# Two-layer streaming encoder on eight cores: the embedding stages reordered, the last one worked by 512 rows, the norm sums held back three blocks

### Which function is being tuned?

```python
for i in range(DEPTH):                                      # two layers
    h = rmsnorm(x, g_mix[i])
    ...                                                     # two token mixers give y
    x = x + y @ w_out[i]                                    # mixer projection
    hf = rmsnorm(x, g_ffn[i])
    up = causal_dwconv(hf @ w_up[i], ffn_conv_w[i], ffn_conv_b[i])
    x = x + (silu(up[..., :D_FF]) * up[..., D_FF:]) @ w_down[i]   # down projection
    # per-layer input embedding
    gate = sigmoid(rmsnorm(x, g_ple[i]) @ w_ple_gate[i])
    x = x + gate * (p[i] @ w_ple_proj[i])
return rmsnorm(x, g_final)                                  # x is 2048 x 1024 on each core
```

### Which lines change?

In an embedding stage the first block's gate is applied before `flush`, so the previous stage's root comes behind it on ScalarE; for the first half this block's sigmoid is written as a tanh. The square of a block is issued behind the next block's sigmoid, and its sums two blocks behind. The last embedding stage (layer 1, second half) has a function of its own, `ple_last`: 16 blocks of 512 rows, six one-bank PSUM tiles, a root for each half of the rows, and 24 of the 32 output tiles emitted between blocks. In the mixer's output projection and the down projection the sums come three blocks behind instead of one. Two of the four row roots are used where they lie in SBUF and no longer go through DRAM. The scaling stream runs in six steps instead of seven, and ahead of the tap building where the two are woven together.

```diff
         class Acc:
-            def __init__(self, hf, keep=False, base=NSCR, lag=1):
-                self.hf, self.keep, self.base, self.lag = hf, keep, base, lag
+            def __init__(self, hf, base=NSCR, rsb=NSCR + 4096, lag=3, late=False, direct=False):
+                self.hf, self.rsb, self.lag, self.late, self.direct = hf, rsb, lag, late, direct
                 self.sq = [AR(base + i * 2048, 2048, BF16, "asq%d" % i) for i in range(lag + 1)]
                 self.b = bank2[3]
                 self.n = 0
 
             def square(self, oc):
                 xk = xs[oc][self.hf]
-                act(self.sq[oc % (self.lag + 1)], self.sq[oc % (self.lag + 1)].ap, xk, xk.ap, AF.Square)
+                q_ = self.sq[oc % (self.lag + 1)]
+                act(q_, q_.ap, xk, xk.ap, AF.Square)
 
             def sums(self):
                 oc = self.n
                 self.n += 1
+                q_ = self.sq[oc % (self.lag + 1)]
                 for t_ in range(2):
                     sl = slice(t_ * 512, (t_ + 1) * 512)
-                    mm(self.b, self.b.ap[:, sl], ones, ones.ap, self.sq[oc % (self.lag + 1)], self.sq[oc % (self.lag + 1)].ap[:, sl], oc == 0, oc == 7, t_ == 1)
+                    mm(self.b, self.b.ap[:, sl], ones, ones.ap, q_, q_.ap[:, sl], oc == 0, oc == 7, t_ == 1)
 
             def step(self, oc):
                 if oc >= self.lag:
                     self.sums()
-                self.square(oc)
+                if not self.late:
+                    self.square(oc)
+                elif oc > 0:
+                    self.square(oc - 1)
+                    if oc == 7:
+                        self.square(7)
 
             def finish(self):
                 while self.n < 8:
                     self.sums()
-                rs = AR(self.base + 2048 * (self.lag + 1), 4096, F32, "ars")
+                rs = AR(self.rsb, 4096, F32, "ars")
                 act(rs, rs.ap, self.b, self.b.ap, AF.Ln, bias=EPS, scale=1.0 / D)
                 act(rs, rs.ap, rs, rs.ap, AF.Exp, scale=-0.5)
                 self.rs = rs
-                if not self.keep:
+                if not self.direct:
                     d_ = rs_t[self.hf]
                     P.dma("sp", lambda e: e.dma_start(out=d_.ap, in_=rs.ap[0:1, :]), out_t=d_, in_t=rs)
 
@@ -570,12 +577,12 @@
             P.dma("sp", lambda e: e.dma_start(out=rs2.ap, in_=d_.ap.to_broadcast([128, T])), out_t=rs2, in_t=d_)
             return rs2
 
-        def scale_steps(l, hf, gcol, dst):
-            rs2 = load_rs(hf)
+        def scale_steps(l, hf, gcol, dst, acc=None):
+            rs2 = load_rs(hf) if acc is None else acc[0].rs
             yield
             n = 0
-            for i in range(7):
-                for _ in range(3 if i < 2 else 2):
+            for i in range(6):
+                for _ in range(3 if i < 4 else 2):
                     t_, kc = n // 8, n % 8
...
@@ -616,11 +623,12 @@
         def taps_ahead(l, side):
             ring_ = [AR(53280 + i * 2304, 2304, BF16, "tap%d" % i) for i in range(4)]
             for g in range(NG):
+                if g % 2 == 0:
+                    next(side, None)
                 d = ring_[g % 4]
                 build_taps(l, g, d, "dve")
                 P.dma("sp", lambda e, d=d, g=g: e.dma_start(out=dg_t[l][g].ap, in_=d.ap), out_t=dg_t[l][g], in_t=d)
                 if g % 2 == 1:
-                    next(side, None)
                     yield
 
         def kview(st, k, ncol):
@@ -1035,7 +1043,7 @@
...
-            acc = Acc(hf, base=57344 if l == 0 and hf == 0 else NSCR)
+            acc = Acc(hf, 57344, 61440) if l == 0 and hf == 0 else Acc(hf)
...
-            acc = Acc(hf)
+            acc = Acc(hf, direct=hf == 1)
             pend.append(acc.finish)
+            faccs[hf] = acc
             if hf == 1:
...
-            first = pg_mm(0)
-            flush()
             sg2 = [AR(i * 4096, 4096, F32, "psg%d" % i) for i in range(2)]
             tp2 = [AR(8192 + i * 4096, 4096, F32, "ptp%d" % i) for i in range(2)]
-            acc = Acc(hf, l == n_layers - 1 and hf == 1, 32768, 2)
-            pend.append(acc.finish)
-            accs.append(acc)
-            for oc in range(8):
+
+            def gated(oc, pg, pp):
                 sg, tp = sg2[oc % 2], tp2[oc % 2]
-                pg, pp = first if oc == 0 else pg_mm(oc)
+                if oc == 0 and hf == 0:
+                    act(sg, sg.ap, pg, pg.ap, AF.Tanh, scale=0.5)
+                    stt(tp, tp.ap, sg, sg.ap, 1.0, pp, pp.ap, ALU.add, ALU.mult)
+                    stt(xs[oc][hf], xs[oc][hf].ap, tp, tp.ap, 0.5, xs[oc][hf], xs[oc][hf].ap, ALU.mult, ALU.add)
+                    return
                 act(sg, sg.ap, pg, pg.ap, AF.Sigmoid)
                 tt(tp, tp.ap, sg, sg.ap, pp, pp.ap, ALU.mult)
                 tt(xs[oc][hf], xs[oc][hf].ap, tp, tp.ap, xs[oc][hf], xs[oc][hf].ap, ALU.add)
+
+            gated(0, *pg_mm(0))
+            flush()
+            acc = Acc(hf, *((32768, 38912) if hf == 0 else (67584, 73728)), lag=2, late=True, direct=hf == 0)
+            pend.append(acc.finish)
+            paccs[hf] = acc
+            for oc in range(8):
+                if oc > 0:
+                    gated(oc, *pg_mm(oc))
                 acc.step(oc)
                 if oc % 4 == 3:
                     wrel(W["pg%d" % (oc // 4)])
                     wrel(W["pp%d" % (oc // 4)])
                 yield
 
-        accs = []
+        faccs = {}
+        paccs = {}
         out_tiles = []
 
-        def final_emit(hf, n, o, rs):
+        class Side:
+            def __init__(self, cls, key):
+                self.cls, self.key = cls, key
+
+            def __getitem__(self, i):
+                return self.cls[self.key]
+
+        def ple_last(l, W, h, pbt, pbv):
+            set_banks(range(6), ())
+            wgs = [wtile(W["pg%d" % i]) for i in range(2)]
+            wps = [wtile(W["pp%d" % i]) for i in range(2)]
+            sg3 = [AR(i * 2048, 2048, F32, "lsg%d" % i) for i in range(4)]
+            tp3 = [AR(8192 + i * 2048, 2048, F32, "ltp%d" % i) for i in range(4)]
+            sq3 = [AR(73728 + i * 1024, 1024, BF16, "lsq%d" % i) for i in range(3)]
+            ost = [AR(53248 + i * 2048, 2048, F32, "ost%d" % i) for i in range(8)]
+            out_tiles.extend(ost)
+            rst = [AR(69632 + i * 2048, 2048, F32, "lrs%d" % i) for i in range(2)]
+
+            def blk(n):
+                t_, oc = n // 8, n % 8
+                os_ = slice(oc % 4 * 128, (oc % 4 + 1) * 128)
+                wg_, wp_ = wgs[oc // 4], wps[oc // 4]
+                wgv, wpv = kview(wg_, 8, 512), kview(wp_, 2, 512)
+                xk = xt[oc][1][t_]
+                pg = ps()
+                for kc in range(8):
+                    mm(pg, pg.ap, wg_, wgv[:, kc, os_], h[kc][t_], h[kc][t_].ap, kc == 0, kc == 7, kc == 7)
+                pp = ps()
+                for kc in range(2):
+                    mm(pp, pp.ap, wp_, wpv[:, kc, os_], pbt, pbv[:, kc, t_ * 512:(t_ + 1) * 512], kc == 0, kc == 1, kc == 1)
+                sg, tp = sg3[n % 4], tp3[n % 4]
+                act(sg, sg.ap, pg, pg.ap, AF.Sigmoid)
+                tt(tp, tp.ap, sg, sg.ap, pp, pp.ap, ALU.mult)
+                tt(xk, xk.ap, tp, tp.ap, xk, xk.ap, ALU.add)
+
+            def square(n):
+                t_, oc = n // 8, n % 8
+                q_, xk = sq3[n % 3], xt[oc][1][t_]
+                act(q_, q_.ap, xk, xk.ap, AF.Square)
+
+            def sums(n):
+                b, q_ = bank1[6 + n // 8], sq3[n % 3]
+                mm(b, b.ap, ones, ones.ap, q_, q_.ap, n % 8 == 0, n % 8 == 7, True)
+
+            def root(t_):
+                b, r_ = bank1[6 + t_], rst[t_]
+                act(r_, r_.ap, b, b.ap, AF.Ln, bias=EPS, scale=1.0 / D)
+                act(r_, r_.ap, r_, r_.ap, AF.Exp, scale=-0.5)
+
+            emitted = [0]
+
+            def emit():
+                n = emitted[0]
+                emitted[0] += 1
+                if n < 16:
+                    final_emit(0, n, ost[n % 8], paccs[0].rs, n // 8)
+                else:
+                    final_emit(1, n - 16, ost[n % 8], rst[0], 0)
+
+            for n in range(16):
+                blk(n)
+                if n == 1:
+                    flush()
+                if n >= 2:
+                    sums(n - 2)
+                if n >= 1:
+                    square(n - 1)
+                if n == 9:
+                    root(0)
+                if 2 <= n < 12:
+                    emit()
+                    if n % 5 in (2, 3, 0):
+                        emit()
+                elif n >= 12:
+                    emit()
+            act(lbt, lbt.ap[:, 2, 0:1], lbt, lbt.ap[:, 2, 1:2], AF.Ln)
+            square(15)
+            sums(14)
+            sums(15)
+            while emitted[0] < 24:
+                emit()
+            root(1)
+            oend = [AR(16384 + i * 2048, 2048, F32, "oend%d" % i) for i in range(8)]
+            out_tiles.extend(oend)
+            for n in range(8, 16):
```

(17 more changed lines are left out.)

### Where does the old version spend its time?

How to read it: one execution, slowest core, us unless ns; L and a number is a source line. 1 busy time by engine, 2 the same in 40 slices (tenths; PEclk the granted TensorE clock), 3 DMA queues, 4 the chain that set the end, 5 groups by cost and what they waited for, 6 DMA issues and landing times.

```text
span 2239.3 us, 29208 instructions; the slowest of 8 cores (2225.9 to 2239.3 us)
## 1 busy us (share of the span) xinstructions
PE 2083.4 (93%) x10176; PEld 983.0 (44%) x10176; DVE 1403.8 (63%) x1861; ACT 1077.4 (48%) x1305; POOL 177.1 (8%) x190
## 2 busy tenths in 40 slices
PE   6988999889999999999898899989999999999985
PEld 1454444544444444444344644445444444444432
DVE  4686357554698349965667645575359852996257
ACT  3645155542677147722455532645247732874143
POOL 2120000000001000010000000000000010001000
PEclk8999999999999999999999999999999999999997
DMA  9946445365544665486446464356354366437434
GB/s 150 169 115 121 63 70 85 114 112 87 76 66 54 88 89 80 53 129 130 67 65 111 109 120 76 44 131 139 55 85 76 51 88 107 76 51 106 61 61 156
DMA packets 220854, 206.35 MB, mean 92 GB/s; under 512 B 19867, under 2 KB 195611, under 8 KB 220710
## 3 DMA queue, kind: packets, MB, share of 16 engines
q0 software_dynamic: 175520, 140.89, 44.2%
q1 hardware_dynamic: 45190, 63.59, 9.2%
HBM read 319.07 MB, written 26.26 MB: 154 GB/s over the span
## 4 chain that ended last, share of the span: by engine, by line
PE 78%; DVE 7%; ACT 7%; issue 4%; DMA 3%; SPq 1%; DVEq 0%; ACTq 0%; POOL 0%; POOLq 0%
PE ps L310 78%; ACT arena L319 5%; DVE arena L323 3%; DVE x_sb L323 1%; ACT L319 1%; DVE arena L327 1%; DMA ws_sb<-w_in 1%; DMA x_sb<-xT 1%; DMA arena<-scr_n 1%; DMA scr_u<-arena 0%; DMA arena<-scr_dg 0%; DVE arena L697 0%; DVE S L323 0%; SPq L774 0%; PE ps L861 0%
## 5 line engine op out<-in xcount | busy, mean ns | idle before, releaser
L310 PE MATMUL ps<-h_sb,ws_sb 128*128 128x512 bf16 x5376 | 1209.7, 383 | 33.4 <-ACT arena L319 16.3
L310 PEld LDWEIGHTS ps<-h_sb,ws_sb 128*128 128x128 bf16 x5376 | 526.3, 99 | 680.1 <-issue 71.4
L310 PE MATMUL ps<-arena,ws_sb 128*128 128x512 bf16 x2816 | 641.7, 383 | 21.5 <-ACT arena L319 10.3
L319 ACT ACTIVATE arena<-ps 128x1024 bf16<-128x1024 f32 (+3 forms) x484 | 400.7, 844 | 375.4 <-PE ps L310 358.4
L327 DVE SCALAR_TENSOR_TENSOR arena<-arena,cv_sb 128x1024 f32<-128x1024 bf16 x352 | 432.1, 1279 | 42.3 <-ACT arena L319 40.8
L310 PEld LDWEIGHTS ps<-arena,ws_sb 128*128 128x128 bf16 x2816 | 276.8, 99 | 362.9 <-issue 40.1
L319 ACT ACTIVATE arena<-x_sb 128x1024 bf16<-128x1024 f32 (+1 forms) x120 | 114.7, 969 | 474.1 <-DVE x_sb L323 364.6
L319 ACT ACTIVATE arena<-ps,cv_sb 128x1024 f32<-128x1024 f32 (+2 forms) x272 | 263.6, 971 | 121.2 <-PE ps L310 93.9
L323 DVE TENSOR_TENSOR arena<-arena 128x1024 bf16<-128x1024 f32 (+3 forms) x252 | 247.3, 1002 | 11.9 <-ACT arena L319 6.6
L319 ACT ACTIVATE arena<-arena 128x512 f32<-128x512 f32 (+3 forms) x256 | 203.2, 811 | 31.6 <-DVE arena L327 13.8
L327 DVE SCALAR_TENSOR_TENSOR arena<-arena,ps 128x1024 f32<-128x1024 f32 x64 | 77.8, 1221 | 188.1 <-PE ps L310 167.5
(11 more groups left out here) (56 smaller groups left out, 698.7 us busy)
## 6 DMA issues: line engine op xcount, KB each, us to landing
ws_sb<-w_up POOLq DMA_DIRECT2D x40, 1024.0 KB, 11.1
ws_sb<-w_in POOLq DMA_DIRECT2D x37, 1024.0 KB, 13.0
ws_sb<-w_down POOLq DMA_DIRECT2D x32, 704.0 KB, 8.5
arena<-scr_dg SPq DMA_DIRECT2D x48, 288.0 KB, 3.1
scr_dg<-arena SPq DMA_DIRECT2D x32, 288.0 KB, 3.5
x_sb<-xT SPq DMA_DIRECT2D x32, 256.0 KB, 8.2
ws_sb<-w_out POOLq DMA_DIRECT2D x8, 1024.0 KB, 11.7
ws_sb<-w_ple_gate POOLq DMA_DIRECT2D x8, 1024.0 KB, 11.6
```

The lines of the kernel that those rows point to most:

```text
L310: P.op("pe", lambda e: e.matmul(out_ap, l_ap, r_ap, start=start, stop=stop), reads=[l_t, r_t], writes=[out_t], inc=inc)
L319: P.op("act", lambda e: e.activation(out=out_ap, in_=in_ap, func=func, **kw), reads=[in_t] + list(rd), writes=[out_t])
```

### What were the times without the change?

| | before |
|---|---|
| time, median of 3 runs | 2245.28 us (2244.7 to 2246.98) |
| the profiled execution's own time; its span, slowest core | 2240.89 us; 2239.3 us |
| PE busy | 2083.4 us, 93% of the span |
| DVE, ACT busy | 1403.8 us (63%), 1077.4 us (48%) |
| ACT table loads | 75, mean 1283 ns |
| chain that ended last | PE 78%, DVE 7%, ACT 7%, issue 4%, DMA 3% |
| PE idle until ACT's arena tiles; until DVE's arena tiles | 67.5 us, 37 times; 20.1 us, 16 times |

### What did the forecast say?

TensorE was taken as the bound around the embedding stages; 25 us at their seams, 5.3 and some 4 us at the end, less a part for the root, later sums nothing: 33 us, so 2212 us, 2202 to 2224 in 8 cases of 10.

### What happened to the run time?

Faster: a run takes 2.2% less time than it did.

The changed kernel takes 2197.62 us (median of four) against 2246.13 us before, a ratio of 0.978 (95% interval 0.9763 to 0.9798), so 45 to 53 us less.

What follows compares the result with a forecast made beforehand.

Steps and rivals of the forecast that it cites:

- later sums should move nothing, since TensorE does not wait in the down projection: Down projection: TensorE is busy for all of 59 us, so issuing the norm sums later gains nothing.
- TensorE as the bound: Around the embedding stages TensorE is the bound; in the down projection it takes 0.214 us a matmul.
- taking the square off the chain of sigmoid, multiply and add is worth little by itself: Within an embedding stage TensorE runs nearly back to back, so moving the square gains little alone.
- The root in front of the first sigmoid: Embedding stages: the second block waits 2.58 us for a sigmoid behind the root; the change takes the root away from there.
- 25 of these 36 us as won: Idle time and slow matmuls at embedding seams: 21 us in layer 0, 15 us estimated in layer 1; 25 us won.
- The wait for the first tile: Start of a new embedding stage: the 3.81 us wait for tile 0 shrinks to about 2 us, some slow matmuls behind, three times.
- The end, 5.3 us for output scalings under the matmuls and some 4 us for shorter tiles and an earlier table load, less a part for the root: Kernel's end: eight scalings of 0.66 us hidden, 5.3 us; some 4 us more; part lost to the root mid last stage.
- The feared way to a slower time: 16 small blocks with output scalings overload VectorE, new order starves TensorE of PSUM tiles in four stages: 2252 us; slower 0.02.

### Why was the prediction wrong?

The change was forecast at 33 us (2212 us, 2202 to 2224) and won some 49 us (ratio 0.978, 45 to 53 us). The kernel is faster because TensorE, which bounds it, waits far less at the heads and ends of its stages: by the lengths of the stages 14 us were won at the projections, 24 us in the first three embedding stages and 12 us in the last stage and the end. The forecast priced the first of the three at nothing.

**The step that failed: "later sums should move nothing, since TensorE does not wait in the down projection".** With the sums of the projections put back one block behind in the kernel after, it took 2212.7 us, 14 to 16 us more; the later sums alone on the kernel before gave a ratio of 0.995 (0.9934 to 0.9966), 8 to 15 us less. Nearly the whole miss is this. The claim rested on a window of the kernel before from 980 to 1039 us, in which TensorE is busy for 59 of 59 us. A wait of 1.82 us for these sums had ended at 979.63. At the head of each projection two or three blocks are worked ahead together, so the sums of block 0 came up four matmuls after its last product, while VectorE's add (1.23 us) and ScalarE's square (1.06 us) still ran, and everything behind them in TensorE's order stood still. Three blocks behind, the wait is gone. Each of the four down projections became 2.84 us shorter and three of the mixer's four projections 2.90 us (the fourth, first in layer 0, did not change; why was not looked into); 0.86 us of each is only moved, as four more matmuls at the head of the next stage. That leaves about 2 us in each of seven stages, 14 us in all.

**TensorE as the bound, and "taking the square off the chain of sigmoid, multiply and add is worth little by itself": the first right, the second wrong.** TensorE's share of the chain that ended last rose from 78 to 83%. With only the square put back ahead of the next sigmoid, the kernel took 2209.4 us, 12 us more; with the root in front as well as before, the square's place is still worth 10.8 us in the first three stages. Within a stage it indeed changes nothing that TensorE sees. But at 4.78 us of chain against 4.75 us of matmuls a block, a delay that the root brings into the second block is not made up: it comes out at the end of the stage, where the next stage waits for the first PSUM tile, 4.3 us instead of 1.42. With the square late the chain has slack to catch up: two blocks behind the root ScalarE waits for TensorE again, 2.8 us in each block.

**The root in front of the first sigmoid, for which a stage's second block was said to wait: right.** With only that put back, the second block waits 2.6 us again in each of three stages, and the kernel took 14 us more (a single time, 2213.3 us against 2199.0). Both parts put back together cost 22 us, most of the sum of 26, so in the main they remove different waits.

**The size, "25 of these 36 us as won" (the idle time and slow matmuls of all four embedding stages): too small.** The first three embedding stages became 7.7, 8.7 and 5.8 us shorter, although two of them took on 0.86 us of sums: 24 us. With the last stage alone put back to its old form, it too was 8.5 us shorter than before (61.9 against 70.3). That is 32 of the 36. The wait for the first tile shrank to 1.42 us, not 2, and the 20 matmuls behind it take 4.48 us as they do without a wait, not longer.

**The end, 5.3 us for output scalings under the matmuls and some 4 us for shorter tiles and an earlier table load, less a part for the root: too large.** From the last gate and embedding matmul to the end of the span it takes 13.5 us instead of 25.7, 12 us less. But the 512-row form brings two waits of its own, 2.05 and 2.52 us, for sums that stand behind a square that stands behind a root, with ten slow matmuls (3.53 us instead of 2.32) and smaller losses: 7.6 us. Put back to 1024 rows the kernel took 5 us more and the stage 3.6 us, and that is what the form is worth. This and the term before it nearly cancel, which is luck: 33 us forecast for the embedding stages and the end, 36 found in the stage lengths (24 + 12). The feared way to a slower time, VectorE overloaded by the small blocks, did not come: TensorE's one wait for VectorE in that stage is the 1.42 us at its head.

**What stays open.** The seven projections, the embedding stages and the end add up to some 50 us, while the median core's span fell by 44.9 us between the two profiled executions (2233.5 to 2188.6). The gap lies in the mixers up to their projections, some 5 us longer in the later profile, with up to 11 us between cores of one run. It need not be an effect of the change: in fifteen other executions of the kernel before the median core took 2234.2 to 2241.8 us, in the middle 2238.2, so the profiled one was the shortest of them; against 2238.2 the span fell by 50 us. Of the use of two roots straight from SBUF and of the scaling ahead of the tap building no run shows a share of its own. With root and square both put back, the first stage of layer 1 had its old length again, and that of layer 0 stayed 1.8 us shorter, about the 1.5 us for which TensorE had waited there for its scaled input; which of the two parts won this was not tried.

### What carries over to other kernels?

A matmul that reads what another engine makes from an earlier matmul held up everything behind it in TensorE's order here (1.82 us at the head of a projection), so place it far enough behind that the other engine is done even at the head of a stage, where the blocks come in another rhythm than in its middle. Read a bound from windows that cover a whole stage with its seams, or from the idle time printed with each row: a window that opens after the wait shows an engine that never waits. Where the periods of two chains are nearly equal, as the 4.78 and 4.75 us here, a delay is carried to the end of the stage; slack takes it out.

### What did the runs show of the hardware?

Waits of nearly equal length cost different amounts behind them. In the kernel before, four matmuls after a wait of 2.58 us in layer 1 took 1.86 us, and four after a wait of 2.58 us in layer 0 took 1.02 us (at 1052.42 us); with the root put first in the kernel after, four after a wait of 2.63 us in layer 0 took 1.02 us and in layer 1 1.55 us. The granted clock of these stretches (the first figure behind the five engines' busy times), first the kernel before, in layer 1:

```profile
2133.00:2136.00 3.00, 2.51 (x6) 0.83 (x7) 2.38 (x2) 0.34 (x1) 0.00 (x0) 0.54 0.46 175
```

and with the root first, in layer 0:

```profile
1050.00:1052.00 2.00, 1.38 (x6) 0.54 (x7) 1.62 (x2) 1.02 (x2) 0.00 (x0) 1.00 0.07 10
```

The first is near the lower of the clock's two levels (1.2 of 2.4 GHz), the second at the higher. After the waits of 1.42 us at the ends of stages here the matmuls ran as fast as without a wait (20 in 4.48 us, 16 in 3.61).

A change of ScalarE's table cost the load alone here. The Trainium skill (ScalarE: Activation LUTs, What ACT_TABLE_LOAD costs) gives some 1283 ns for the load and some 1380 ns more for a drain with it; in the last stage of the kernel after, a square that ends at 2167.32 us is followed by a load at 2167.34 us, the load takes 1.28 us, and the next activation starts 0.01 us behind it, so this trace bears out the load and not the drain.
